# Stick-breaking attention: where the value product stands between two sets of transposes on TensorE

### Which function is being tuned?

```python
z = jnp.einsum("bhqd,bhkd->bhqk", qblk.astype(jnp.float32), kf) * scale
mask = kpos[None, :] < qpos[:, None]
log_keep = jnp.where(mask, jax.nn.log_sigmoid(-z), 0.0)
suffix = lax.cumsum(log_keep, axis=3, reverse=True) - log_keep
a = jnp.where(mask, jnp.exp(jax.nn.log_sigmoid(z) + suffix), 0.0)
return jnp.einsum("bhqk,bhkd->bhqd", a, vf)
```

### What was edited?

On TensorE the value product of pair s - 5 now stands between the turnings of the first and the second 128 queries of pair s - 3. It stood behind both.

```diff
                         scores(slot)
                     if 0 <= slot - TURN_LAG < n_pairs:
                         turn(slot - TURN_LAG, 0)
-                        turn(slot - TURN_LAG, 1)
                     if 0 <= slot - VALUE_LAG < n_pairs:
                         value(slot - VALUE_LAG)
+                    if 0 <= slot - TURN_LAG < n_pairs:
+                        turn(slot - TURN_LAG, 1)
```

### Where does the old version spend its time?

How to read it: one execution, slowest core, us unless ns; L and a number is a source line. 1 busy time by engine, 2 the same in 40 slices (tenths; PEclk the granted TensorE clock), 3 DMA queues, 4 the chain that set the end, 5 groups by cost and what they waited for, 6 DMA issues and landing times. The chain is left out here.

```text
span 2435.6 us, 35128 instructions
## 1 busy us (share of the span) xinstructions
PE 2170.3 (89%) x11996; PEld 1857.5 (76%) x11997; DVE 1453.7 (60%) x1897; ACT 1226.3 (50%) x1724; POOL 820.9 (34%) x730
## 2 busy tenths in 40 slices
PE   4999999997799999998899929999999999999950
PEld 3788888886677787777788718888888888888850
DVE  6322323332688887887666576665567687666428
ACT  5321210111688888887434226664556666565523
POOL 1222122220566666665555401122122122121116
PEclk9999999999899999999899959999999999999985
DMA  4333321111633322221444357888688898896535
GB/s 164 121 113 112 106 76 44 44 39 42 192 96 79 79 61 64 57 59 28 165 147 138 118 214 261 288 299 287 208 288 302 293 382 294 291 363 210 149 95 242
DMA packets 173048, 402.45 MB, mean 165 GB/s; under 512 B 11808, under 2 KB 44576, under 8 KB 168864
## 3 DMA queue, kind: packets, MB, share of 16 engines
q1 hardware_dynamic: 151136, 332.47, 39.5%
q0 software_dynamic: 17712, 65.31, 10.8%
q10 hardware_dynamic: 4112, 3.55, 0.4%
HBM read 316.08 MB, written 85.21 MB: 165 GB/s over the span
## 5 line engine op out<-in xcount | busy, mean ns | idle before, releaser
L512 PE MATMUL p_proj_ps<-p_h_tr,p_w_hi 128*128 128x512 f32 x1536 | 478.5, 393 | 1.6 <-DVE p_qk_out L404 1.6
L726 POOL TENSOR_TENSOR a_share<-a_share,a_left 128x512 f32<-128x512 f32 (+2 forms) x320 | 333.6, 1047 | 208.9 <-DVE a_left L801 201.0
L512 PEld LDWEIGHTS p_proj_ps<-p_h_tr,p_w_hi 128*128 128x128 f32 x1536 | 285.2, 188 | 59.0 <-issue 2.3
L1638 DVE TENSOR_TENSOR e_w_lo<-w_raw,e_w_hi 128x1024 fp32r<-128x1024 f32 x256 | 296.0, 1218 | 34.6 <-ACT e_w_hi L1596 33.5
L512 PE MATMUL p_proj_ps<-p_h_tr,p_w_lo 128*128 128x512 f32 x768 | 299.4, 390 | 0.0
L1694 PE MATMUL e_half_ps<-e_w_hi,e_tok_tr 128*128 128x256 f32 x1536 | 280.4, 281 | 0.0
L801 DVE TENSOR_TENSOR_SCAN a_left<-a_keep,a_left,a_zero_ps 128x513 f32<-128x513 f32 x192 | 239.8, 1269 | 24.6 <-ACT a_keep L780 24.5
L1694 PE MATMUL e_out_ps<-e_w_hi,e_hid_tr 128*128 128x512 f32 x768 | 254.0, 402 | 0.0
L1694 PE MATMUL e_gate_ps<-gate_hi,e_tok_tr 128*128 128x512 f32 x768 | 250.9, 398 | 2.6 <-DVE e_tok_tr L1643 2.6
L1596 ACT CAST e_w_hi<-w_raw 128x2048 fp32r<-128x2048 f32 x128 | 237.3, 1908 | 27.7 <-DMA w_raw<-w_down_in 27.7
L1694 PEld LDWEIGHTS e_half_ps<-e_w_hi,e_tok_tr 128*128 128x128 f32 x1536 | 239.3, 189 | 2.2
(11 more groups left out here) (241 smaller groups left out, 4345.6 us busy)
## 6 DMA issues: line engine op xcount, KB each, us to landing
w_raw<-w_gate_in SPq DMA_DIRECT2D x32, 2048.0 KB, 10.2
w_raw<-w_up_in SPq DMA_DIRECT2D x32, 2048.0 KB, 13.3
w_raw<-w_down_in SPq DMA_DIRECT2D x32, 2048.0 KB, 13.4
qk_scratch<-p_qk_out SPq DMA_DIRECT2D x32, 512.0 KB, 3.5
p_w_raw<-w_in_in POOLq DMA_DIRECT2D x25, 512.0 KB, 4.4
even_heads<-qk_scratch SPq DMA_DIRECT2D x24, 512.0 KB, 10.6
p_region<-x_in SPq DMA_DIRECT2D x16, 512.0 KB, 4.3
v_scratch<-p_region SPq DMA_DIRECT2D x32, 256.0 KB, 3.0
```

What stands on the lines that cost most here:

```text
L512: last = pe.matmul(proj_ps[tg][:], w[parity][:, k, :], h[:, k, tg * BANK:(tg + 1) * BANK], start=n == 0, stop=n == len(terms) - 1)
L726: pool.tensor_tensor(share_now, share_now, left[n % E_BUFS][:, i, after], ALU.mult).then_inc(weighted, 1)
L1638: dve.tensor_tensor(quarter(lo[w], q), quarter(raw[w][0 if w == down else parity], q), quarter(hi[w], q).bitcast(F32), ALU.subtract).then_ ...
```

### How fast was the old version?

| what | value |
|---|---|
| time, median of 3 (lowest, highest) | 2437.14 us (2434.86, 2438.79) |
| profiled execution: time, span | 2437.25 us, 2435.6 us |
| mean granted TensorE clock | 0.958 of full |
| attention: first and last turning | 626.6 us, 1147.4 us |
| 800 to 900 us: TensorE, VectorE, ScalarE, GpSimd busy | 90.62, 81.33, 82.24, 63.63 us |
| 900 to 1000 us: the same | 91.71, 80.88, 82.82, 62.50 us |
| GpSimd product (L726), 320 in the stage | 333.6 us |
| scans (L801), 192 of full width | 239.8 us, 1269 ns each |
| turnings (L870), 1088 of 128x128 | 160.0 us, 275 ns each, overlapping |

### Did it help?

The kernel now needs 0.95% more time.

| | before | after |
|---|---|---|
| time, median | 2437.77 us | 2459.09 us |
| lowest, highest of 4 | 2434.86, 2438.79 us | 2458.4, 2462.33 us |
| profiled span | 2435.6 us | 2456.8 us |
| last turning starts | 1147.4 us | 1172.0 us |
| TensorE busy, then idle, in the stage (626 us to the last turning) | 471.3, 49.7 us | 479.7, 66.3 us |

The changed kernel is slower: ratio 1.0095, 95% interval 1.0079 to 1.0111. The attention stage ends 24.6 us later; between the windows of the table (521 and 546 us) TensorE has 16.6 us more idle time and 8.4 us more busy time. The trace of the kernel before lacks 12 of the stage's matmul records, so up to some 2 us of the 8.4 us (an estimate from the mean busy time of one) may be idle time instead. The whole kernel is 21 us longer, so some 3 us come back behind the stage; where was not followed up.

A forecast was written before the change was run, and what follows sets the result against it. TensorE was taken as the fullest engine of the attention stage, idle some 8 of 100 us. 35 us of removable gaps less 21 us at group ends gave 14 us, rounded down to 12 us: 2425 us, range 2406 to 2441 us.

The forecast's parts named there:

- The gaps ahead of the second turning would be filled: Attention stage, TensorE: 1.89 us of ready value products fill the waits for the PSUM buffer; 35 us removable, other releasers counted.
- the 25.1 us of this wait: Attention stage: TensorE's second turning waits for VectorE's low half to free its PSUM buffer, 25.1 us in 53 pieces.
- its 16.9 us of weight loads: Attention stage: another 16.9 us of waits, put on GpSimd's product.
- The value product at a group start was taken to wait as long as before: At 32 group ends: value product waits 1.44 us for the output to be taken away; the second turning now stands behind.
- up to 1 us: Slots with 1.89 us of value product: the copy after the second turning comes later by up to 1 us.
- ScalarE's 2.18 us of idle time: ScalarE waits 2.18 us for TensorE soon after the late copy, so most of that delay should be absorbed.
- 0.25 us of TensorE and 0.4 us of delayed scans for each group end: Cost of the second turning standing behind the value product's wait at 32 group ends, 21 us in all.
- The way to a slower kernel: Every group: late copies delay `keep` and VectorE's scans, TensorE waits for GpSimd; 1.1 us lost per group end, 2447 us.
- The chance of 0.19 for slower: Whole kernel: chance 0.19 of being slower by over 0.2%, against 0.66 for faster by over 0.2%.

### Why was the prediction wrong?

The prediction gave 2425 us, 12 us less than before, from 35 us won in filled gaps and 21 us paid at group ends; the kernel took 2459.09 us, 21 us more (ratio 1.0095, 1.0079 to 1.0111).

**The main cause.** At each group start but the very first TensorE waits until the previous group's output has left PSUM, and the new order makes that output leave later: these waits grew from 17.3 to 61.4 us over the stage. The chain is: value product of 1.9 us, second turning, copy on ScalarE, `keep`, then side by side ScalarE's half of the output and VectorE's scan, and only then VectorE's addition of the halves. With the output taken away earlier, in the idle time that the new order opens on ScalarE and VectorE, and the new order kept, the kernel took 2403.66 us.

- **The gaps ahead of the second turning would be filled: right.** TensorE's wait for VectorE's low part fell from 30.5 to 3.4 us. The term was taken as 35 us and is 27 us of TensorE's idle time. The prediction added gaps with other releasers to the 25.1 us of this wait in its window; how much of its 16.9 us of weight loads went in, it does not say, and weight loads run beside the matmuls and show in part the same gaps. With the output taken away earlier, the new order took 2403.66 us and the old one 2468.75 us; those 65 us are not the gain of the filled gaps alone, as in the old order the early output makes ScalarE and VectorE wait (42.5 us for the value product, 22.0 us for ScalarE's half).
- **The value product at a group start was taken to wait as long as before: this is the step that failed.** The prediction moved only the second turning behind an unchanged wait of 1.44 us. The wait itself grew, to 2.50 us in the same place. The late copy and `keep` of the slot ahead, which the prediction saw ("up to 1 us"), were said to be absorbed in ScalarE's 2.18 us of idle time. That idle time lies inside a group; at a group's end ScalarE's half of the output stands straight behind the late `keep` and VectorE's addition behind the scan that waits for it, with TensorE waiting for both. Of the 44.1 us by which these waits grew, 32.1 us stay when the slots that start a group have the old order back (49.4 us), and 12.0 us go.
- **0.25 us of TensorE and 0.4 us of delayed scans for each group end, 21 us, for the second turning held up behind the wait: not the main item, and as a price of the group ends too small.** With the old order restored in the slots that start a group alone, where those turnings are, the kernel still took 2451.98 us and the wait was still 49.4 us. The held turning is thus worth some 7 us net: TensorE idled some 12 us less and was busy some 8 us longer at a lower mean clock (0.96 against 0.97). With the new order only in the slots of the slow value product (every second pair, up to 1.89 us against about 1 us for the others), none of which starts a group, it took 2450.16 us; in the slots of the quick one alone 2442.65 us. Two thirds of the loss come from the slow value product ahead of a late turning.
- **The clock was not in the sum.** Behind each of the nine waits of 2.50 to 2.67 us TensorE's granted clock was 0.51 to 0.68 over a stretch of 4 us, which is mostly its 1.2 GHz level; over the stage it was 0.97, against 1.00 before. TensorE did the same work in 8.4 us more of busy time (up to 2 us of it may be missing records of the first trace). So the loss in the stage is 16.6 us of idle and 8.4 us of busy time. No run took away the clock alone; that it is a third of the loss is read from the two traces, and the share is not fixed: with the old order back at group starts alone the stage had 4.4 us more idle and 16.6 us more busy time than before, at a mean clock of 0.96.
- **The way to a slower kernel was named, with the wrong releaser.** The prediction had `keep` and the scans late and TensorE waiting for GpSimd, at 2447 us. `keep` and the scans are late (VectorE waits 84.9 us for `keep`, 35.4 us before), but weight loads of turnings waited for GpSimd 1.9 us, 21.0 us before. What waits is the value product, for the output. The chance of 0.19 for slower was too small for a delay whose reader was not looked for.

The Trainium skill, in "PSUM — Partial Sum Buffer", section "Engine vs sequencer instructions", says that matmuls start and complete in program order. The trace agrees: after the change two turnings of 128x128 started at 972.29 us, behind the value product that began at 971.77 us after its wait; before, all three of this slot ran at 958.46 us, ahead of it.

### What carries over to other kernels?

An instruction with ready operands fills a gap only where nothing that it pushes back is on a loop of its own: follow the pushed one through the other engines to its last reader, above all at the ends of accumulation groups, where a whole tile changes hands. When an engine's order changes, the right order of its partners changes too: the same early eviction cost 34 us with the old order and won 55 us with the new one. Total waits by releaser, compared across the two traces, showed both halves of this trade at once: 27.1 us of gaps filled, 44.1 us of waits added.

### What did the runs show of the hardware?

TensorE's clock fell behind single waits of a few microseconds in an otherwise full stage. In the changed kernel it did so behind all seven waits of 2.50 to 2.51 us (0.57 from 972 to 976 us, behind the one that ended at 971.77 us) and both of 2.67 us, while behind the fourteen waits of 2.12 to 2.14 us no stretch of 4 us showed less than 0.95. The length of one wait does not settle it alone: with the new order in the slots of the slow value product only, the stretch from 940 to 944 us had 0.57 behind a wait of 1.70 us, while other waits of that length there left the clock up; and in the kernel before, one of seven waits of 1.42 to 1.44 us was followed by a fall (0.77 and 0.80 in the two stretches from 960 us). What else decides is open.

The Trainium skill, in "TensorE: Matmul & The Clock Gate", section "HAM oscillation — how this bites in real kernels", describes waits for DMA between bursts of matmuls after which the next burst starts at the half rate. The changed kernel's trace agrees behind its waits of 2.50 us and more, which are for other engines, and shows no fall behind those of 2.12 to 2.14 us.

With the new order in slow-value slots only, the idle time in the stage was 54.2 us, just 4.5 us more than before, while the busy time was 484.8 us, 13.5 us more, at a mean clock of 0.96: there the fallen clock is the larger part of the loss.
